# Attention with the values stationary and the probabilities divided before they are turned

### What does this kernel compute?

```python
def hybrid_attention(x, w_in, sinks, w_out):     # 16 heads of 64
    proj = x @ w_in
    qa, ka, va, qb, kb, vb = jnp.split(proj, EVEN_SPLITS, axis=-1)
    ...
    o = jnp.concatenate([oa, ob], axis=-1).astype(x.dtype)
    return o @ w_out

# oa: 8 query heads on 2 key heads, window of 128 keys, a sink per head
    m = jnp.maximum(jnp.max(logits, axis=-1, keepdims=True), sink)
    p = jnp.exp(logits - m)
    denom = jnp.sum(p, axis=-1, keepdims=True) + jnp.exp(sink - m)
    o = jnp.einsum('bnhgqk,bnkhd->bnqhgd', p / denom, vv)

# ob: 8 heads; with 512 tokens each query sees its own block of 256 keys
# causally and the one block that lies wholly before it
        p = jax.nn.softmax(logits, axis=-1)
```

### What was edited?

The probabilities are divided by their sums on VectorE, in place, before they are turned (`norm_probs`), where the output was divided after the product (`keep_heads`, removed). In the product with the values the two operands change places: 64 columns of values are stationary and 128 turned probabilities stream. The output then comes out turned already, head 0 of a pair on partitions 0 to 63 and head 1 on 64 to 127 of one bank, so the two heads' products stand on the two column halves of the array, one after the other in the order of issue. `turn_out` is no longer called in the attention; ScalarE and VectorE read the high and low parts of each pair's output straight from bank 6 or 7 when the pair ends. Some buffers move.

```diff
--- before.py
+++ after.py
@@ -102,7 +102,6 @@
               [("v", 2), ("f", 3), ("q", 3), ("down", 1)], [("v", 3), ("g", 3), ("down", 2)]]),
 }
 UNITS = [0, 4, 8, 14, 20]
-TURN_OUT_AT = {5: 0, 10: 1, 16: 2}
 FILLS = {u: (int(u != 18), 0 if u < 2 else 2 if 8 <= u < 12 else 1 if u < 15 else 0) for u in range(UNITS[4])}
 
 
@@ -142,11 +141,8 @@
             if u + 2 < UNITS[4]:
                 steps.append(("scores", u + 2))
             steps += fill(FILLS[u][0])
-            if u in TURN_OUT_AT:
-                steps.append(("turn_out", TURN_OUT_AT[u]))
-
             steps += [("values", u)] + fill(FILLS[u][1])
-        return steps + [("turn_out", 3)] + fill(2)
+        return steps + fill(2)
     for g in range(4):
         own = [("level", g, a) for a in range(0 if g == 0 else 2, 8)] + [("turn_keys", g), ("updates", g)]
         n = 4 * len(MIXER_SLABS[kind][1][g]) - 4
@@ -220,7 +216,7 @@
 
     before = [[p[0] for p in phases[:n] if p[0] != "ffn"] for n in range(len(phases))]
     block_base = [sum(mixer_blocks(kind) for kind in kinds) for kinds in before]
-    out_base = [8 * len(kinds) for kinds in before]
+    out_base = [8 * kinds.count("hgrn") for kinds in before]
 
     with ExitStack() as ctx:
         def sb(name, shape, dt=F32):
@@ -280,17 +276,21 @@
 
 
         q_t = cut(2, 2, T)
-        k_swa = cut(2, T)
         k_moba = cut(2, 2, T)
         v_swa = cut(NT, P)
-        v_moba = cut(2, NT, GW)
+        v_moba_even = cut(NT, GW)
+        cursor[0] += 2 * T
+        v_moba = [v_moba_even, cut(NT, GW)]
         probs = cut(2, 8 * P)
+        cursor[0] += 2 * T
         probs_t = cut(2, 8 * P)
-        att_out_even = cut(NT, GW)
+        assert cursor[0] == 12800
         dist_swa = cut(7 * P)
         dist_moba = [cut(3 * P), cut(3 * P), cut(4 * P)]
 
-        att_out = [att_out_even, gate[:].rearrange("p j t -> p (j t)").rearrange("p (t n) -> p t n", n=GW)]
+        k_swa = gate
+        odd_hi = a_hi[:, 0:2].rearrange("p k j t -> p k (j t)")
+        odd_lo = a_lo[:, 3:5].rearrange("p k j t -> p k (j t)")
 
         cursor[0] = 0
         decay = cut(2, 2, T)
@@ -314,8 +314,8 @@
         neg_max = sb("neg_max", [P, 3, 4])
         sums = sb("sums", [P, 4, 4])
         sink_part = sb("sink_part", [P, 4, 4])
-        inv_sum = sb("inv_sum", [P, 2, 4])
-        total = sb("total", [P, 2, 4])
+        inv_sum = sb("inv_sum", [P, 2, 2, 2])
+        total = sb("total", [P, 2, 2])
         sink_b = sb("sink_b", [P, 8])
         neg_sink = sb("neg_sink", [P, 8])
         norm_b = sb("norm_b", [P, P])
@@ -387,8 +387,8 @@
         probs_turned = sem("probs_turned")
         probs_t_act = sem("probs_t_act")
         probs_t_dve = sem("probs_t_dve")
-        head_done = sem("head_done")
-        head_kept = sem("head_kept")
+        probs_normed = sem("probs_normed")
+        pair_done = sem("pair_done")
         out_turned = sem("out_turned")
         keys_ready = sem("keys_ready")
         level_done = sem("level_done")
@@ -801,7 +801,7 @@
                 elif name == "kb":
                     op = act.activation(k_moba[:, g % 2, j, :], src, ACT.Copy)
                 elif name == "vb":
-                    op = act.activation(v_moba[:, g % 2, 2 * j:2 * j + 2, :], two_tiles, ACT.Copy)
+                    op = act.activation(v_moba[g % 2][:, 2 * j:2 * j + 2, :], two_tiles, ACT.Copy)
                 elif name == "f":
                     if g:
                         act.wait_ge(keys_ready, 2 * (g - 1) + j + 1)
@@ -841,6 +841,16 @@
             def probs_first_bank(u):
                 act.wait_ge(probs_turned, u + 1)
                 act.activation(probs_t[:, u % 2, 0:4 * P], bank[4], ACT.Copy).then_inc(probs_t_act, 1)
+
+            def pair_out_high(pair, K0):
+                g, j = divmod(pair, 2)
+                act.wait_ge(pair_done, pair + 1)
+                src, dst = bank[6 + j], (odd_hi if g % 2 else h_hi)[:, j, :]
+                if g == 3:
+                    src, dst = src.rearrange("p (c n) -> p c n", c=2), last_h(xt_hi, j)
+                elif g == 2:
+                    act.wait_ge(y_done, 8 * (K0 + 1))
+                act.activation(dst, src, ACT.Copy).then_inc(h_hi_done, 1)
 
@@ -922,6 +932,8 @@
                             exponentials(step[1])
                         elif step[0] == "turn_probs":
                             probs_first_bank(step[1])
+                        elif step[0] == "values" and attention_unit(step[1])[3]:
+                            pair_out_high(attention_unit(step[1])[0], K0)
                         elif step[0] == "turn_keys":
                             for h in range(2):
                                 act.wait_ge(keys_turned, 2 * step[1] + h + 1)
@@ -1099,25 +1111,33 @@
                 dve.tensor_copy(probs_t[:, u % 2, 4 * P:2 * unit_blocks(u) * P],
                                 bank[5][:, 0:(2 * unit_blocks(u) - 4) * P]).then_inc(probs_t_dve, 1)
 
-            def keep_heads(u):
-
-                pair, _, _, ends = attention_unit(u)
-                if not ends:
-                    return
-                dve.wait_ge(head_done, pair + 1)
+            def norm_probs(u):
+
+                pair, tiles, _, _ = attention_unit(u)
+                own = (slice(None), slice(2 * (pair % 2), 2 * (pair % 2) + 2), slice(tiles[0][0], tiles[-1][0] + 1))
+                inv = inv_sum[:, u % 2, :, 0:len(tiles)]
                 dve.wait_ge(exp_done, u + 1)
-                of_group = 2 * (pair % 2)
-                sum_ = sums[:, of_group:of_group + 2, :]
-                if pair < 4:
-                    then(dve.tensor_tensor(total[:], sum_, sink_part[:, of_group:of_group + 2, :], ALU.add))
+                dve.wait_ge(probs_normed, u)
+                sum_ = sums[own]
+                if u < UNITS[2]:
+                    then(dve.tensor_tensor(total[:], sum_, sink_part[own], ALU.add))
                     sum_ = total[:]
-                then(dve.reciprocal(inv_sum[:], sum_))
+                then(dve.reciprocal(inv, sum_))
+                at = 0
                 for i in range(2):
-                    cols = slice((of_group + i) * HD, (of_group + i + 1) * HD)
-                    op = dve.tensor_tensor(att_out[pair // 2 % 2][:, :, cols],
-                                           bank[6 + i][:, 0:NT * HD].rearrange("p (t n) -> p t n", n=HD),
-                                           inv_sum[:, i, :, None].broadcast_to([P, NT, HD]), ALU.mult)
-                op.then_inc(head_kept, 1)
+                    for n_, (_, keys) in enumerate(tiles):
+                        part = probs[:, u % 2, at:at + len(keys) * P]
+                        op = dve.tensor_scalar(part, part, inv_sum[:, u % 2, i, n_:n_ + 1], None, ALU.mult)
+                        at += len(keys) * P
+                op.then_inc(probs_normed, 1)
+
+            def pair_out_low(pair, H0):
+                g, j = divmod(pair, 2)
+                dve.wait_ge(h_hi_done, 2 * H0 + pair + 1)
+                src, high_, low_ = bank[6 + j], (odd_hi if g % 2 else h_hi)[:, j, :], (odd_lo if g % 2 else h_lo)[:, j, :]
+                if g == 3:
+                    src, high_, low_ = src.rearrange("p (c n) -> p c n", c=2), last_h(xt_hi, j), last_h(xt_lo, j)
+                dve.tensor_tensor(low_, src, high_.bitcast(F32), ALU.subtract).then_inc(h_lo_done, 1)
 
             def decays_and_keys(g, j, first_block):
 
@@ -1359,9 +1379,10 @@
                         elif step[0] == "scores":
                             logits(step[1])
                         elif step[0] == "turn_probs":
+                            norm_probs(step[1])
                             probs_second_bank(step[1])
-                        elif step[0] == "values":
-                            keep_heads(step[1])
+                        elif step[0] == "values" and attention_unit(step[1])[3]:
+                            pair_out_low(attention_unit(step[1])[0], H0)
                         elif step[0] == "level":
                             level(step[1], step[2])
                         elif step[0] == "updates":
@@ -1468,14 +1489,16 @@
                 for t in range(NT):
                     down_quarter(s, K, H, t, bank[4:8])
 
-            def left_operand(c, t, last):
-
+            def left_operand(c, t, last, odd=False):
+
+                if odd:
+                    return odd_hi[:, c, t * P:(t + 1) * P], odd_lo[:, c, t * P:(t + 1) * P]
                 if last:
                     in_half = slice(t % 2 * P, t % 2 * P + P)
                     return last_h(xt_hi, c)[:, t // 2, in_half], last_h(xt_lo, c)[:, t // 2, in_half]
                 return h_hi[:, c, t * P:(t + 1) * P], h_lo[:, c, t * P:(t + 1) * P]
 
-            def down_quarter(s, K, H, t, banks, last=False):
+            def down_quarter(s, K, H, t, banks, last=False, odd=False):
 
                 slot = slot_of[s]
                 if t == 0:
@@ -1488,7 +1511,7 @@
```

(50 more changed lines are left out.)

### Where does the old version spend its time?

One profiled execution on the slowest core, in us unless ns is written; L12 is line 12 of the kernel. 1 busy time (PEld: TensorE's weight loads), 2 busy tenths in 40 slices (PEclk: granted clock), 3 DMA queues, 4 the chain that ended last, 5 costly groups with the idle time before them and its releaser, 6 DMA issues.

```text
span 2013.7 us, 25063 instructions
## 1 busy us (share of the span) xinstructions
PE 1970.4 (98%) x10329; PEld 1682.5 (84%) x10329; DVE 1064.2 (53%) x1467; ACT 629.7 (31%) x786; POOL 921.8 (46%) x598
## 2 busy tenths in 40 slices
PE   8999999999989999999999999999999999999997
PEld 7888888988879888888988888898998988888886
DVE  2555472554363665654466656353543674466545
ACT  3333232254332333322233332232232123233330
POOL 4554464632223655445456535543443344465533
PEclk9999999999999999999999999999999999999999
DMA  6232323221204233232423323241211203323221
GB/s 231 84 107 82 126 84 105 89 84 43 68 16 147 84 111 109 74 105 84 147 84 105 104 85 105 84 126 59 68 64 64 63 25 123 126 84 120 89 85 42
DMA packets 135137, 185.45 MB, mean 92 GB/s; under 512 B 3168, under 2 KB 119024, under 8 KB 135024
## 3 DMA queue, kind: packets, MB, share of 16 engines
q1 hardware_dynamic: 134864, 183.59, 27.4%
q10 hardware_dynamic: 160, 0.26, 0.1%
HBM read 181.48 MB, written 2.10 MB: 91 GB/s over the span
## 4 chain that ended last, share of the span: by engine, by line
PE 92%; DVE 4%; POOL 3%; ACT 1%; issue 0%; DMA 0%; SPq 0%; DVEq 0%; ACTq 0%
PE psum L1388 28%; PE psum L1389 28%; PE psum L1390 28%; PE psum L1651 3%; POOL w_lo L664 2%; PE psum L1627 1%; PE psum L1594 1%; PE psum L1409 1%; PE psum L1609 1%; DVE x L1051 0%; ACT w_hi L726 0%; DVE x L1222 0%; PE psum L1689 0%; PE psum L1679 0%; DMA raw<-in_ffn_w 0%
## 5 line engine op out<-in xcount | busy, mean ns | idle before, releaser
L664 POOL TENSOR_TENSOR w_lo<-raw,w_hi 128x512 fp32r<-128x512 f32 x524 | 867.0, 1686 | 929.2 <-ACT w_hi L726 904.6
L1388 PE MATMUL psum<-xt_hi,w_hi 128*128 128x512 f32 (+1 forms) x1824 | 680.0, 373 | 11.9 <-DVE xt_lo L950 7.4
L1389 PE MATMUL psum<-xt_lo,w_hi 128*128 128x512 f32 (+1 forms) x1824 | 674.9, 370 | 0.0
L1390 PE MATMUL psum<-xt_hi,w_lo 128*128 128x512 f32 (+1 forms) x1824 | 674.9, 370 | 0.0
L1388 PEld LDWEIGHTS psum<-xt_hi,w_hi 128*128 128x128 f32 x1824 | 347.6, 191 | 75.5 <-issue 12.1
L1390 PEld LDWEIGHTS psum<-xt_hi,w_lo 128*128 128x128 f32 x1824 | 347.2, 190 | 57.4
L1389 PEld LDWEIGHTS psum<-xt_lo,w_hi 128*128 128x128 f32 x1824 | 347.7, 191 | 55.4
L726 ACT ACTIVATE w_hi<-raw 128x2048 fp32r<-128x2048 f32 x133 | 253.7, 1910 | 304.9 <-PE psum L1390 304.0
L1011 DVE SCALAR_TENSOR_TENSOR x<-psum,x 128x512 f32<-128x512 f32 x224 | 146.0, 685 | 134.8 <-PE psum L1390 131.1
L740 ACT ACTIVATE gate<-psum 128x512 f32<-128x512 f32 x88 | 52.5, 597 | 310.1 <-PE psum L1390 310.0
L1388 PE MATMUL psum<-w_hi,h_hi 128*128 128x512 f32 x352 | 140.1, 398 | 2.6 <-DVE x L1051 2.6
(11 more groups left out here) (153 smaller groups left out, 2206.9 us busy)
## 6 DMA issues: line engine op xcount, KB each, us to landing
raw<-in_ffn_w SPq DMA_DIRECT2D x116, 1024.0 KB, 5.4
raw_odd<-in_ffn_w SPq DMA_DIRECT2D x16, 1024.0 KB, 5.0
raw<-in_hgrn_w_in SPq DMA_DIRECT2D x16, 1024.0 KB, 5.4
raw<-in_attn_w_in SPq DMA_DIRECT2D x9, 1024.0 KB, 5.3
raw<-in_attn_w_out SPq DMA_DIRECT2D x4, 1024.0 KB, 4.9
raw<-in_hgrn_w_out SPq DMA_DIRECT2D x4, 1024.0 KB, 4.9
lng<-in_ln_g SPq DMA_DIRECT2D x6, 512.0 KB, 4.2
lnb<-in_ln_b SPq DMA_DIRECT2D x6, 512.0 KB, 5.3
```

Source lines behind the costliest of these rows:

```text
L664: op = pool.tensor_tensor(w_lo[:, slot_of[s], cols], raw[:, slot_of[s], cols], w_hi[:, slot_of[s], cols].bitcast(F32), ALU.subtract)
L1388: pe.matmul(out_, w[0], xs[0], start=first, stop=False)
L1389: pe.matmul(out_, w[0], xs[1], start=False, stop=False)
L1390: return pe.matmul(out_, w[1], xs[0], start=False, stop=last)
```

### What were the times without the change?

| | before |
|---|---|
| time, median of 3 | 2015.11 us |
| the profiled execution | 2015.4 us, span 2013.7 us |
| TensorE products busy | 1970.4 us (98%) |
| VectorE, ScalarE, GpSimd busy | 1064.2, 629.7, 921.8 us |
| chain that ended last | TensorE 92%, VectorE 4%, GpSimd 3%, ScalarE 1% |
| 414 to 580 us: TensorE busy | 164.5 of 166 us |
| same stretch: VectorE, ScalarE busy | 73.6, 70.1 us |
| granted TensorE clock | 0.993 over the span, 1.00 in the attention |

### What did the forecast say?

The prediction took TensorE to bound the kernel (busy 1970.4 of 2013.7 us): 18 us off and 12 us of stalls on make 6 us less, so 2009 us, range 1999 to 2019.

### Did it help?

Slower: a run takes 0.7% more time than it did.

The changed kernel takes 2029.26 us (median of 4, 2027.89 to 2030.55) against 2015.11 us before: the ratio is 1.007, 95% interval 1.0055 to 1.0084. It is slower by 14 us, outside the forecast range of 1999 to 2019 us. The profiled execution spans 2028.8 us.

A forecast was written before the change was run, and what follows sets the result against it.

The forecast's parts named there:

- 18 us saved on TensorE: Attention phase: output transposes with their wait (5.3 us) and cheaper value products (13 us) together go.
- 12 us of new waits: Attention phase: TensorE stalls, mostly at pair ends, because the division now comes before the transposes; about 12 us in all.
- About 3.8 and 3 us of waiting at the two pair ends without a quarter between: Transposes there wait for ScalarE's exponentials and output copy, VectorE's low part and the division: some 3.8 and about 3 us.
- About 5.5 us in smaller waits: Four pair ends with one quarter between lose about 1 us each, the last attention units 1.5 us.
- Four pair ends with a quarter between: Pair ends in the attention with one quarter between: TensorE loses about 1 us at each.
- The division's own work, taken at some 20 us of VectorE: VectorE scales 136 blocks of 128 columns before the transposes, some 20 us, mostly in its idle time.
- The output transposes and their wait go, 5.3 us: The 32 transposes of the attention output, 2.1 + 2.1 us with 1.1 us of waiting before them, go from TensorE.
- Column halves overlap as row halves do, so a record falls from 0.12 to 0.07 us and 13 us go: Value products on TensorE: overlapping column halves with half the weights take 19 us in place of 32.6, 13 us less.
- The other side: column halves do not overlap, 2022 us: Value products stay at 33 us; only 5.3 us go against 12 us of stalls: about 2022 us; chance of slower 0.16.

### Why was the prediction wrong?

The forecast was 2009 us, from 18 us saved on TensorE and 12 us of new waits; measured were 2029.3 us. Beside the kernel with no division at all (2002.6 us), the saving is 12.2 us and the division costs 26.7 us: of the 20 us missed, some 15 lie in what comes and some 6 in what goes.

**The main cause: the division of the next unit waits, in VectorE's order, behind a pair's output, at two places where TensorE has nothing else to do.** TensorE stood 9.0 and 6.7 us at the transposes of the probabilities there and ran at half clock for some 6 us after each. With the division moved ahead of the output's low part at these two places alone, the kernel took 2012.65 us, 16.6 us less than the changed kernel's 2029.3 us and a little faster than the kernel before it (ratio 0.9987, 0.9977 to 0.9996). With no division at all it took 2002.6 us.

**"About 3.8 and 3 us of waiting at the two pair ends without a quarter between": the right places, but three terms of the chain were missing.** A quarter is a part of a large projection, put between attention steps to fill TensorE's time; at these two places there is none. This is the step that failed; the waits measured 9.0 and 6.7 us. What it left out:

- ScalarE copies the high part of a weight slab (1.9 us) between its exponentials and the pair's output. At the first place a block of a projection (0.6 us) is kept there as well. Before the change TensorE's next transposes did not wait for them. With ScalarE copying the output before the weight slab, which also put the division ahead of GpSimd's work, the waits were 4.4 and 2.55 us and the kernel took 2018.9 us.
- The slab's copy starts GpSimd's subtractions, and beside them the division's four instructions (two of 128 and two of 256 columns) took 3.8 and 4.1 us in place of 1.0. With GpSimd held until the division was done they took 1.01 us both times, and the kernel took 2022.3 us. The Trainium skill's "SBUF — State Buffer", section "Who interferes with whom", says that `tensor_scalar` can enter a two-port mode of VectorE which shares its ports with GpSimd under an exclusive lock, so that the later one stands still until the other's instruction is over. The measured slowing agrees with it; the mode itself is not seen in the profile. For the first place the sum is then 3.8 + 0.6 + 1.9 + 2.8 = 9.1 us. The timeline, from the end of the value products to the transposes, has 1.2 us of exponentials, 0.5 for the block, 1.8 for the slab, 0.6 and 0.6 for the two parts of the output, 0.5 for the sums and 3.8 for the division: 9.0 us. At the second place the slab's copy had begun before the products ended, and 1.1 us of it counted.
- The half clock after each long wait: about 2.7 us each time, 5.4 us together, which the forecast did not hold at all.

The two places were to cost 6.8 us; with the half clock they cost 21.1.

**"About 5.5 us in smaller waits": 8.2 us (23.9 less 15.7).** The idea was right, the places only in part. Four pair ends with a quarter between were to lose 1 us each; two lost 0.9 us and two nothing, while two units whose quarters bring additions to VectorE ahead of the division lost 1.6 us each. The division's own work, taken at some 20 us of VectorE, measured 32.7 us in all, since in five of the 20 units it ran slowly beside GpSimd.

**"The output transposes and their wait go, 5.3 us": right in kind.** In the timelines of the kernel without a division beside the kernel before, they gave 4.6 us.

**"Column halves overlap as row halves do, so a record falls from 0.12 to 0.07 us and 13 us go": right in the mechanism, mis-sized in what it is worth.** The record measured 0.071 us, and with the heads' products issued apart it took 0.097 us and the kernel 6.9 us more. But the busy time of a small group holds a tail that runs under the next product, and it overstates what the group costs in the stream. From its start to the start of what follows, a group of 12 records fell from 1.28 to 0.81 us and one of 16 from 1.72 to 1.02 us (from 1.25 and 1.70 us where a long product follows in the kernel before too):

The kernel before, timeline of TensorE:

```profile
414.17 1.45 PE L1627 MATMUL psum<-arena 128*128 128x64 f32 x12
415.45 1.04 PE L1609 MATMUL psum<-ident,arena 128*128 128x128 f32 x8
...
420.35 1.89 PE L1627 MATMUL psum<-arena 128*128 128x64 f32 x16
422.07 0.82 PE L1609 MATMUL psum<-ident,arena 128*128 128x128 f32 x6
```

The changed kernel, the same view:

```profile
438.96 0.88 PE L1649 MATMUL psum<-arena 128*64 128x128 f32 x12
439.77 0.50 PE L1409 MATMUL psum<-xt_hi,w_hi 128*128 128x512 f32 x1
...
447.62 1.09 PE L1649 MATMUL psum<-arena 128*64 128x128 f32 x16
448.64 0.50 PE L1409 MATMUL psum<-xt_hi,w_hi 128*128 128x512 f32 x1
```

Over all 20 groups, that is 29.2 us before the change and 17.9 us in the kernel without a division, 11.3 us less. But there the groups also begin about 0.1 us later behind a long product (4.02 us after the score group's start in place of 3.92), 2 us in all, and TensorE waits 2.7 us for ScalarE's copies in place of 1.9, so some 8.5 us are left. With the transposes' 4.6 us this makes 13.1 us against the 12.2 us measured; the last microsecond stays open. Some 7 of the 11 us are overlap: with the two heads' products issued one head after the other, the groups took 25.3 us, against 18.4 us in the changed kernel. (That order also makes neighbours of products that add to the same output, and no run separates the two; nor did a run test that row halves overlap, as the forecast read the score products.) The Trainium skill's "TensorE: Matmul & The Clock Gate", section "Part 3: Packing small matmuls — row/col tiling", reports 2.38 times for three column tiles with 512 streamed columns; here, with two halves and 128 columns in float32, it is 26.4 / 19.3 = 1.37 times in busy time against the same products with one half after the other, and 25.3 / 18.4 = 1.38 times from start to start.

**"The other side: column halves do not overlap, 2022 us": not what happened.** The products kept their promise in kind, and the loss came through the waits. The trace bears out the 26.7 us that the division costs where it stands: 23.9 us of waits and 5.4 us at half clock are 29.3 us; the kernel without a division waits 1.3 us longer for ScalarE elsewhere (2.7 in place of 1.4 us). Another 1 us comes at the start of the last SwiGLU layer, which the change does not touch: TensorE runs at half clock there after a wait of 2.59 us, for 3.1 us in the changed kernel, for 5.4 us in the one without a division and for 5.8 us in the kernel before. That leaves 27.0 us.

### What carries over to other kernels?

When a step is moved in front of a bottleneck engine, write down what stands ahead of it in each in-order engine's queue at every place where the bottleneck has no other work, copies for other purposes included, and ask whether the step needs any of that; if not, put it first. Take the durations in such a chain from rows in which the same neighbours run, and add the clock for any gap of some microseconds (2.55 us alone was free here, 3.6 us was not, and 2.59 us soon after a wait of 1.25 us was not either). Price small products from start to start, not by busy time over count.

### What did the runs show of the hardware?

- A VectorE `tensor_scalar` in place takes 284 ns for 128x128 float32 and 348 ns for 128x256 alone, and 1157 and 853 ns on average beside GpSimd's subtractions in the first long wait; two of each take 1.01 us alone and 3.78 or 4.07 us beside them. VectorE's subtraction from PSUM (L1140) took 0.69 us with GpSimd working, as without.
- TensorE restarts at half clock (0.50) after waits of 9.0, 6.7, 6.2, 4.4 and 3.6 us, and at full clock after single waits of 2.55 us and 1.6 us. But a wait of 2.59 us that follows one of 1.25 us, with 1.1 us of transposes between, is also followed by half clock, as in the kernel before:

```profile
600.68 1.09 PE L1409 MATMUL psum<-ident,x 128*128 128x128 f32 x8 [1.25 <-DVE x L1226]
604.36 0.35 PE L1388 MATMUL psum<-xt_hi,w_hi 128*128 128x256 f32 x1 [2.59 <-DVE xt_lo L950]
...
606.00:608.00 2.00, 2.00 (x11) 2.00 (x10) 2.00 (x4) 0.00 (x0) 0.47 (x1) 0.50 0.00 0
```

- Products of float32 with 64 stationary and 128 streamed columns: 0.071 us a record with the column halves alternating, 0.097 us with them in turn; 128 stationary and 64 streamed took 0.120 us.
